# Layer 0 weights stored by partition, so that a load is 128 long runs

### What does this kernel compute?

```python
def adaln(cond, w, b):
    return jnp.split(jax.nn.silu(cond) @ w + b, 3, axis=-1)      # shift, scale, gate

def layer_ab(x, xc, c, c_ctx, w_ada, b_ada, norm_g, w_in, ...):   # layer 0
    shift, scale, gate = adaln(c[:, None, :], w_ada, b_ada)       # w_ada: 1024 x 3072
    cshift, cscale, cgate = adaln(c_ctx, w_ada, b_ada)
    h = rms_norm(x, norm_g) * (1 + scale) + shift                 # x: 2048 x 1024
    hc = rms_norm(xc, norm_g) * (1 + cscale) + cshift             # xc: 256 x 1024
    u, uc = h @ w_in, hc @ w_in                                   # w_in: 1024 x 2816
    # columns of w_in: conv value 512, conv gate 512, q 512, k 128, v 128, z 1024
    ...                                       # grouped-query attention || conformer conv
    y = jnp.concatenate([y_a, y_b], -1) * jax.nn.silu(z)
    return x + gate * (y @ w_out), ...
# layer 1: Fourier mixing || neighbourhood attention, then a final RMSNorm
```

### What was edited?

The host stores each adaLN block of both layers, and each piece of the layer 0 input weights, so that the elements that go to one partition lie behind one another (8 row groups times the block's columns). Each load of them is then 128 runs, one for each partition. The conv weights come as two transfers (gate and value of two column groups together) in place of four, and the matmuls' weight addresses follow. Layer 1's input weights and both output weights stay as they were.

```diff
-    w_ada_d = [din("w_ada0", [D, 3072]), din("w_ada1", [D, 3072])]
+    w_ada_d = [din("w_ada0", [6, 128, KC * 512]), din("w_ada1", [6, 128, KC * 512])]
-    w_in_d = [din("w_in0", [D, AB_IN]), din("w_in1", [D, CD_IN])]
+    w_in_d = [din("w_in0", [128, KC * AB_IN]), din("w_in1", [D, CD_IN])]
-    W0_LOADS = ['conv_gate', 'conv', 'z0', 'na_v', 'out1']
+    W0_LOADS = ['conv', 'z0', 'na_v', 'out1']
...
+    SLOTF = [YTf[:, 4096 * i:4096 * (i + 1)] for i in range(4)]
+    SLOT = [v.rearrange("p (k n) -> p k n", k=KC) for v in SLOTF]
+    W0f, W1f = W0[:].rearrange("p k n -> p (k n)"), W1[:].rearrange("p k n -> p (k n)")
+    WCVF = [W0f[:, 4096 * i:4096 * (i + 1)] for i in range(2)]
+    WCV = [v.rearrange("p (k n) -> p k n", k=KC) for v in WCVF]
...
         for i in (2, 0, 3, 1):
-            pool.dma_start(out=SLOT[SLOT_OF[i]], in_=w_ada_d[0].rearrange("(k q) n -> q k n", q=128)[:, :, i * 512:(i + 1) * 512]).then_inc(d_pl[SLOT_OF[i]], 16)
+            pool.dma_start(out=SLOTF[SLOT_OF[i]], in_=w_ada_d[0][i]).then_inc(d_pl[SLOT_OF[i]], 16)
         for half in range(2):
-            wload(pool, W0, [d_cg, d_w0][half], w_in_d[0], 512 + 256 * half, 256, 512 + 256 * half)
-            wload(pool, W0, [d_cg, d_w0][half], w_in_d[0], 256 * half, 256, 256 * half)
-        pool.dma_start(out=WKV, in_=w_in_d[0].rearrange("(k q) n -> q k n", q=128)[:, :, 1536:1792]).then_inc(d_kv, 16)
-        wload(pool, W1, d_w1, w_in_d[0], 1024, 512)
+            pool.dma_start(out=WCVF[half], in_=w_in_d[0][:, 4096 * half:4096 * (half + 1)]).then_inc([d_cg, d_w0][half], 16)
+        pool.dma_start(out=WKV.rearrange("p k n -> p (k n)"), in_=w_in_d[0][:, 8192:10240]).then_inc(d_kv, 16)
+        pool.dma_start(out=W1f, in_=w_in_d[0][:, 10240:14336]).then_inc(d_w1, 16)
...
-        pool.dma_start(out=SLOT[1], in_=w_ada_d[l].rearrange("(k q) n -> q k n", q=128)[:, :, c0:c0 + 512]).then_inc(d_ar, 16)
+        pool.dma_start(out=SLOTF[1], in_=w_ada_d[l][blk]).then_inc(d_ar, 16)
...
-        wload(pool, W0, d_w0, w_in_d[0], 1792, 1024)
+        pool.dma_start(out=W0[:], in_=w_in_d[0][:, 14336:22528].rearrange("q (k n) -> q k n", k=KC)).then_inc(d_w0, 16)
...
-                    pe.wait_ge(d_cg, 32)
+                    pe.wait_ge(d_cg, 16)
...
-                    m = pe.matmul(bank(0)[:, 0:bn], W0[:, k, 512 + cc * 128:512 + (cc + 1) * 128], HT[:, k, b0:b0 + bn],
+                    m = pe.matmul(bank(0)[:, 0:bn], WCV[cc // 2][:, k, (cc % 2) * 128:(cc % 2 + 1) * 128], HT[:, k, b0:b0 + bn],
...
-                    m = pe.matmul(bank(VBANK[n % 2])[:, 0:bn], W0[:, k, cc * 128:(cc + 1) * 128], HT[:, k, b0:b0 + bn],
+                    m = pe.matmul(bank(VBANK[n % 2])[:, 0:bn], WCV[cc // 2][:, k, 256 + (cc % 2) * 128:256 + (cc % 2 + 1) * 128], HT[:, k, b0:b0 + bn],
...
+def _by_partition(w):
+
+    k, n = w.shape[0] // 128, w.shape[1]
+    return w.reshape(k, 128, n).transpose(1, 0, 2).reshape(128, k * n)
```

More of the change, by code:

```diff
@@ L240, in build @@
     YTf = YT[:].rearrange("p c t -> p (c t)")
-    SLOT = [YTf[:, 4096 * i:4096 * (i + 1)].rearrange("p (k n) -> p k n", k=KC) for i in range(4)]
+    SLOTF = [YTf[:, 4096 * i:4096 * (i + 1)] for i in range(4)]
[3 more added lines that the diff above has]
+    WCV = [v.rearrange("p (k n) -> p k n", k=KC) for v in WCVF]
     SCR = YTf[:, 16384:18432].rearrange("p (a b) -> p a b", a=16)
@@ L500, in pool_row_load @@
             pool.wait_ge(ar_pe, r)
-        l, c0 = (0, 2048 + 512 * r) if r < 2 else (1, 512 * (r - 2))
-        pool.dma_start(out=SLOT[1], in_=w_ada_d[l].rearrange("(k q) n -> q k n", q=128)[:, :, c0:c0 + 512]).then_inc(d_ar, 16)
+        l, blk = (0, 4 + r) if r < 2 else (1, r - 2)
+        pool.dma_start(out=SLOTF[1], in_=w_ada_d[l][blk]).then_inc(d_ar, 16)
     def sp_row_bias(sp, r):
@@ L2099 @@
     out_order = np.concatenate([np.arange(512), 512 + heads])
+    in_pieces = [np.r_[512:768, 0:256], np.r_[768:1024, 256:512], np.r_[1536:1792], np.r_[1024:1536], np.r_[1792:2816]]
     shared = {
@@ L2102 @@
         "conv_w4": _conv_taps(f(ab_conv_w)[0]), "mask32": np.tile(np.eye(32, dtype=np.float32), (4, 1)),
-        "w_ada0": f(ab_w_ada)[0], "w_ada1": f(cd_w_ada)[0],
+        "w_ada0": np.stack([_by_partition(f(ab_w_ada)[0][:, 512 * i:512 * (i + 1)]) for i in range(6)], 0),
+        "w_ada1": np.stack([_by_partition(f(cd_w_ada)[0][:, 512 * i:512 * (i + 1)]) for i in range(6)], 0),
         "ada0_rows": np.concatenate([f(ab_b_ada)[0, 0:2048].reshape(2, D), f(ab_norm_g)[0].reshape(1, D)], 0),
@@ L2106 @@
         "rows_g": np.repeat(f(cd_norm_g)[0].reshape(2, 1, 512), 2, 1),
-        "w_in0": np.ascontiguousarray(f(ab_w_in)[0][:, in_order]), "w_in1": f(cd_w_in)[0],
+        "w_in0": np.concatenate([_by_partition(f(ab_w_in)[0][:, in_order][:, cols]) for cols in in_pieces], 1), "w_in1": f(cd_w_in)[0],
         "w_out0": np.ascontiguousarray(f(ab_w_out)[0][out_order]), "w_out1": f(cd_w_out)[0],
```

### Where does the old version spend its time?

One profiled execution on the slowest core, in us unless ns is written; L12 is line 12 of the kernel. 1 busy time (PEld: TensorE's weight loads), 2 busy tenths in 40 slices (PEclk: granted clock), 3 DMA queues, 4 the chain that ended last, 5 costly groups with the idle time before them and its releaser, 6 DMA issues.

```text
span 1083.0 us, 20246 instructions; the slowest of 8 cores (1064.8 to 1083.0 us)
## 1 busy us (share of the span) xinstructions
PE 949.9 (88%) x6754; PEld 392.1 (36%) x6821; DVE 588.8 (54%) x1011; ACT 708.4 (65%) x950; POOL 102.0 (9%) x169
## 2 busy tenths in 40 slices
PE   4878888789899998999999997889898999999883
PEld 1333444433233332332444453334343333333331
DVE  3467787654424334433667774453423655564667
ACT  3156764579799998999867884412124868785532
POOL 6021010000000000000011011000100000001322
PEclk9899999989899998999999998999999999999997
DMA  9994662682121120601234447230630133043676
GB/s 178 163 219 66 133 98 40 88 142 60 40 49 45 39 54 1 125 8 40 79 117 125 148 137 137 98 30 1 88 30 1 11 50 55 15 99 57 133 168 227
DMA packets 59890, 91.86 MB, mean 85 GB/s; under 512 B 17639, under 2 KB 41703, under 8 KB 59661
## 3 DMA queue, kind: packets, MB, share of 16 engines
q0 software_dynamic: 41456, 38.47, 25.4%
q1 hardware_dynamic: 18334, 52.09, 15.4%
HBM read 96.18 MB, written 16.81 MB: 104 GB/s over the span
## 4 chain that ended last, share of the span: by engine, by line
PE 61%; ACT 12%; DMA 9%; DVE 8%; issue 8%; another core or an unknown queue 1%; ACTq 0%; POOL 0%; DVEq 0%; POOLq 0%; SPq 0%
PE PS L1771 8%; PE PS L874 6%; DMA YT<-w_ada 6%; ACT ARENA L947 5%; PE PS L889 5%; PE PS L1111 4%; PE PS L1128 3%; PE PS L901 3%; PE PS L1671 3%; PE PS L1748 3%; PE PS L1783 3%; PE PS L1429 3%; PE PS L1803 2%; PE PS L918 2%; PE PS L1180 2%
## 5 line engine op out<-in xcount | busy, mean ns | idle before, releaser
L947 ACT ACTIVATE ARENA<-PS 128x1024 bf16<-128x1024 f32 x292 | 274.1, 1050 | 13.3 <-PE PS L874 11.8
L874 PE MATMUL PS<-ARENA 64*128 64x512 bf16 x576 | 115.5, 393 | 11.7 <-ACT ARENA L947 7.9
L1771 PE MATMUL PS<-HT,W 128*128 128x512 bf16 (+1 forms) x398 | 92.0, 376 | 3.9 <-issue 2.5
L889 PE MATMUL PS<-ARENA 128*64 128x512 bf16 x584 | 93.8, 402 | 0.2 <-ACT ARENA L947 0.2
L1865 ACT ACTIVATE ARENA<-PS 128x1024 bf16<-128x1024 f32 (+1 forms) x68 | 65.3, 984 | 35.5 <-PE PS L1783 35.4
L874 PEld LDWEIGHTS PS<-ARENA 64*128 64x128 bf16 x576 | 31.9, 93 | 121.3 <-issue 121.3
L984 DVE TENSOR_SCALAR YT<-PS,VT 128x512 bf16<-128x512 f32 (+1 forms) x20 | 13.9, 696 | 101.4 <-PE PS L918 101.4
L1111 PE MATMUL PS<-HT,W 128*128 128x512 bf16 (+1 forms) x318 | 64.9, 358 | 0.1
L1128 PE MATMUL PS<-ARENA,YT 128*128 128x512 bf16 x278 | 63.8, 379 | 0.7 <-issue 0.2
L1671 PE MATMUL PS<-W,YT 128*128 128x512 bf16 x249 | 56.7, 379 | 8.4 <-DVE YT L1919 4.7
L901 PE MATMUL PS<-ARENA 128*32 128x256 bf16 x1168 | 59.6, 282 | 0.8 <-DVE ARENA L975 0.8
(11 more groups left out here) (237 smaller groups left out, 1645.1 us busy)
## 6 DMA issues: line engine op xcount, KB each, us to landing
YT<-w_ada POOLq DMA_DIRECT2D x12, 1024.0 KB, 13.9
XTB<-x SPq DMA_DIRECT2D x16, 512.0 KB, 5.4
xs<-ARENA SPq DMA_DIRECT2D x16, 512.0 KB, 3.1
out<-ARENA SPq DMA_DIRECT2D x12, 512.0 KB, 5.8
ARENA<-ARENA SPq DMA_DIRECT2D x64, 82.7 KB, 2.1
ARENA<-x SPq DMA_DIRECT2D x10, 512.0 KB, 4.6
ARENA<-ARENA SPq DMA_DIRECT2D x64, 65.8 KB, 2.0
W<-w_in POOLq DMA_DIRECT2D x4, 1024.0 KB, 14.9
```

Source lines behind the costliest of these rows:

```text
L874: m = pe.matmul(to, k, QT[64 * h:64 * (h + 1), p, b * 512:(b + 1) * 512], start=True, stop=True)
L889: pe.matmul(bank(4 + u % 2)[64 * h:64 * (h + 1), :], VA0[:, kt, 128 * h:128 * h + 64], PTs[n % NPT][:, h, :], start=first, stop=last)
L947: act.activation(PTs[n % NPT], PSt[n % 2][:, :].rearrange("p (a n) -> p a n", a=2), AF.Exp, scale=0.125).then_inc(at_e, 1)
L1771: m = pe.matmul(bank(6 + f % 2)[:, 0:tn], Wn[:, k, w0:w0 + 128], HT[:, k, t0:t0 + tn], start=(k == 0), stop=(k == KC - 1))
```

### How long did it take before?

| what | value |
|---|---|
| median of 3 runs | 1085.75 us (1080.89 to 1087.07) |
| profiled execution, its own time | 1084.59 us |
| its span on the slowest core | 1083.0 us |
| spans of the 8 cores | 1064.8 to 1083.0 us |
| granted TensorE clock, by core | 0.970 to 0.980 |
| TensorE busy, over the span | 949.9 us (88%) |
| ScalarE, VectorE, GpSimd busy | 708.4, 588.8, 102.0 us |
| software DMA queue (GpSimd's) | 41456 packets, 38.47 MB, 25.4% of 16 engines |
| hardware DMA queue (SyncE's) | 18334 packets, 52.09 MB, 15.4% |
| adaLN block load, issue to landing | x12, 1024 KB each, median 13.9 us |

### Did it help?

New time over old: 1.0084, so slower.

The changed kernel took 1093.47 us (median of 7 runs, 1091.4 to 1096.39) beside 1085.75 us before: a ratio of 1.0084, with a 95% interval of 1.0062 to 1.0105. It is slower by 0.8%, where 1.6% faster had been forecast.

The account below looks back on a forecast made before the run. The prediction took the kernel's start to be bound by transfers, with TensorE waiting for adaLN weights. Savings of 10 + 6 + 4 = 20 us, less some 2 us, gave 1068 us against 1085.75 before, range 1058 to 1080.

Parts of the forecast that it names:

- The prediction's sum: Whole kernel: 10 + 6 + 4 = 20 us saved, less some 2 us for work that other engines make wait.
- the first projection start some 10 us sooner: Kernel start: products run at TensorE's pace, first projection 9 to 12 us sooner, entered in the sum as 10.
- The first block lands near 12 us in place of 20: Kernel start: first adaLN block, sharing engines with x tiles in long packets, lands near 12 us in place of 20.
- a part of it: Kernel start: x tiles that come later take back a part of the 9 to 12 us gain; no separate size.
- 0.085 in place of 0.119 ns a byte, 9 us for the four blocks: Layer 0 loads: at the bias tables' price per byte, four adaLN blocks of 1.05 MB save 9 us of DMA.
- The waits for conv and q weights go, 6 us: After the first projection: the 4.08 us q-weight wait and about 2 us for the second conv half go.
- Row blocks save 4 us of 14.05, twice: Later adaLN loads: each row block saves some 4 of 14.05 us, twice on the path; TensorE sees perhaps half.
- The other side: Kernel start: long weight packets delay x tiles until normalisation sets the start, ending near 1088 us; 0.03 for any slower kernel.

### Why was the prediction wrong?

**The main cause: long weight packets starve the x tiles.** The prediction's sum let the first projection start some 10 us sooner and took late x tiles for a small part of that; this is the step that failed. The fourth x tile came 33 us later and the first projection 17.8 us later. Each DMA engine served the two queues in turn, one packet each: 802 packets of either between 8 and 50 us on core 4. Up to the landing of the fourth x tile the software queue (weights) passed 1257 packets beside the hardware queue's 1333 before the change, 997 beside 1191 after it, and 987 beside 1199 with the first adaLN blocks cut into half runs; the weight bytes in them were 1.27, 6.86 and 3.85 MB. So the fourth tile was squared at 20.6, 53.7 and 36.1 us (medians over the cores), and the first projection started at 52.1, 69.9 and 52.5 us. With only the first four adaLN blocks put back in short runs, and everything else of the change kept, the kernel took 1079.7 us, 0.52% faster than before; the whole change took 1093.47 us, 0.84% slower. Between the two ratios, 0.9948 and 1.0084, lie 1.4%, some 15 us: that is what the four loads cost in the company of the other long runs. The Trainium skill, in "DMA: Bandwidth & Descriptors", section "Queues, rings and completion order", says that each engine goes round-robin between its queue rows at the granularity of a packet; the packet counts agree, 802 beside 802.

**It takes both halves.** The kernel before with the four adaLN blocks alone in long runs took 1083.24 us, a ratio of 1.0009, no measurable change. Its fourth tile came at 40.1 us, and the adaLN products last until past 40 us anyway, so most of the delay was hidden. Only when the conv, k, v and q weights are long too does the tile come 13.6 us later still, far past that slack, and the first projection goes from 56.2 to 69.9 us.

**"The first block lands near 12 us in place of 20": nearly right.** TensorE took it at 14.2 us in place of 20.8 (medians over the cores). The reason was the right one, long packets win their share from x: with the weights held until x had landed, it was taken at 23.8 us in long runs and 25.3 in short ones, so of the 6.6 us only some 1.5 are left. The prediction then took only the winner's side into its sum and charged the loser as "a part of it". The loser, the fourth x tile, set the start. In place of 10 us saved up to the first projection, 17.8 us were lost.

**"0.085 in place of 0.119 ns a byte, 9 us for the four blocks": wrong for these blocks.** The price came from the bias tables, loaded late in layer 1, when the cores start that load at 754.5 to 770.8 us and do not all load at once, and from a stretch before in which x packets also took engine time. With the weights held until x had landed, core 1 received adaLN blocks at 165 GB/s in packets of 7.5 KB on average and at 167 GB/s in packets of 1 KB. These are bytes written as bf16; twice as many are read, 330 to 334 GB/s. Even with x out of the way, the changed kernel's first projection started at 54.2 us, no earlier than the 52.1 of before, and it took 1084.94 us. What holds that rate was not isolated; that it is memory shared between cores is an inference from the faster bias-table load, 1.57 MB from 772 to 780 us on core 0, which is 196 GB/s written and 392 read. The Trainium skill, in "DMA: Bandwidth & Descriptors", section "Specifications", gives about 358 GB/s of memory bandwidth for a core, two cores to a stack; the reads at 330 to 334 GB/s agree with that, and the 392 GB/s of the bias tables, loaded when not all cores load, are above it, and there the measurement stands.

**"The waits for conv and q weights go, 6 us": the waits go, the 6 us mostly do not, and the size looks right by luck.** From the first projection to the first q product it took 28.0 us before and 21.4 after. But most of that is the late start, which gave the loads time to land: with the adaLN blocks alone in long runs and the conv weights still in short ones, the first projection was late too and the distance was 22.3 us. With the start as early as before (first four blocks in short runs, all other runs long) it was 26.8 us, 1.2 less than before; with the weights held in both kernels it was 25.7 us in long runs and 26.9 in short ones, again 1.2 less. Without the late start the next x tiles are waited for in place of the weights. The runs of the conv weights had been 512 bytes written, and there length does count: 176 GB/s long, 127 GB/s short, on one core in the same stretch. Over the whole kernel the gain is about half a per cent: 0.9948 with the first four blocks in short runs, and 0.9984 beside 1.0031 with weights held in both, the latter at the edge of the noise. Where in the kernel the rest of that gain comes in was not located.

**"Row blocks save 4 us of 14.05, twice": wrong.** The 14.05 us were one load on the slowest core. The median time from issue to landing of a core's twelve adaLN loads, taken over the cores, was 10.5 us before and 10.6 after, and from the first q product to the first scores the kernels took 142.5 and 142.3 us. So of the 4 us in the sum nothing can be seen. These blocks had runs of 1 KB written, which were no slower than long ones above (167 beside 165 GB/s).

**The other side was named and priced too low.** The prediction's strongest way to a slower kernel was this one, x tiles held up so far that normalisation sets the start; it was to end near 1088 us, with a chance of 0.03 for any slower kernel, and it came to 1093.47. Counting turns sizes it from the trace of the kernel before: about 1330 packets of the hardware queue, 83 an engine, passed before the fourth tile was squared. A weight packet of 8 KB, at the prediction's own 0.085 ns a byte, is 0.7 us, and 83 of them are 58 us. This is an estimate, rough because some 250 of the packets passed ahead of any weights; the tile was squared at 53.7.

**A small part of the 17.8 us is TensorE's clock.** TensorE waited 19.48 us, from 37.7 to 57.2 us on core 4, and from 57 to 70 us, up to the first projection, the granted clock was 0.50, the lower of its levels (1.2 GHz), with TensorE busy 9.4 us. The kernel before had a short stretch like it, 3.0 us busy from 41 to 44 us at 0.50. At the higher level (2.4 GHz) such work takes about half as long, so the clock makes at most some 3 us of the delay, an estimate from these rows. The slow first conv products (3.19 us for seven, where eight later took 1.73) are no loss of the change: before it they took 3.47 us for eight.

### What carries over to other kernels?

Where two queues share the DMA engines, count packets and not bytes: a queue with 8 KB packets took 84% of the engines' time from one with packets of 4 KB and less, and lengthening a background load can starve the load that the kernel waits for. Lengthen only the runs that are slow for their shortness (here 512 bytes written, 127 GB/s against 176; not 1 KB, 167 against 165), and keep short those that travel beside urgent tiles. A table of small rows ahead of an urgent tile in the same queue costs a turn for each row. Take the price of a transfer from a stretch with the same number of cores loading.

### What did the runs show that I had not expected?

Cutting the first four blocks' packets from 8 KB to 4 KB was enough to bring the kernel from 1093.47 to 1080.79 us: at the first projection the cost of a late tile is nothing up to the slack of the other chain, and then grows one for one. With the fourth tile at 20.6, 36.1, 40.1 and 53.7 us the first projection came at 52.1, 52.5, 56.2 and 69.9, so the slack ends near 36 us.

Fewer runs also made GpSimd's issues shorter, so that its memset of 3.07 us moved from 11.72 to 6.23 us (core 4) and fell on VectorE's cast, which took 4.16 us where it had taken 1.23. The cast ended 1.09 us after the memset (10.39 and 9.30 us). On core 6, where it ran at 4.67 us, ahead of the memset, it took 1.38 us. The Trainium skill, in "SBUF — State Buffer", section "SBUF: two separate sides", describes a port pair that GpSimd and, in some of its operations, VectorE lock exclusively for a whole instruction; the two rows agree. The first adaLN block landed later than this, so it cost nothing.
